# A decoder-layer kernel on eight cores: start-up reordered, and all later conditioning blocks read between the u and k tiles

**Profile.** How to read it: one execution, slowest core, us unless ns; L and a number is a source line. 1 busy time by engine, 2 the same in 40 slices (tenths; PEclk the granted TensorE clock), 3 DMA queues, 4 the chain that set the end, 5 groups by cost and what they waited for, 6 DMA issues and landing times.

```text
span 1094.6 us, 16520 instructions; the slowest of 8 cores (1079.6 to 1094.6 us)
## 1 busy us (share of the span) xinstructions
PE 1004.2 (92%) x6381; PEld 673.3 (62%) x6381; DVE 808.0 (74%) x1362; ACT 610.6 (56%) x914; POOL 157.4 (14%) x262
## 2 busy tenths in 40 slices
PE   1779997899989989999998889999999999999998
PEld 0457775676766766777887654455555555555543
DVE  7646342598987789698674369888888888888877
ACT  1423224598866586423225345377777777776762
POOL 3222221232222310011335300000000000000000
PEclk9888998999989999999999889699999999999998
DMA  9999984999988977664676999999999999999991
GB/s 277 305 312 306 317 258 140 326 327 322 323 313 269 334 291 271 233 217 143 220 222 215 296 336 335 331 332 338 327 340 326 327 345 322 337 332 326 343 334 64
DMA packets 89230, 318.39 MB, mean 291 GB/s; under 512 B 12136, under 2 KB 12600, under 8 KB 88304
## 3 DMA queue, kind: packets, MB, share of 16 engines
q1 hardware_dynamic: 54112, 191.61, 52.8%
q0 software_dynamic: 34720, 125.46, 34.7%
q10 hardware_dynamic: 320, 0.26, 0.1%
HBM read 315.91 MB, written 1.38 MB: 290 GB/s over the span
## 4 chain that ended last, share of the span: by engine, by line
PE 56%; DMA 20%; DVE 16%; ACT 5%; issue 3%; SPq 0%; ACTq 0%; DVEq 0%
PE psb L779 10%; PE psb L780 9%; PE psb L1472 8%; PE psb L1474 7%; PE psb L1473 7%; DMA raw<-wst 7%; PE psb L464 5%; DMA adr<-ada 5%; DVE wlo L430 5%; DMA rawr<-wst 4%; DMA rawm<-wst 3%; ACT whi L426 3%; PE psb L1543 1%; DVE stats L522 1%; PE psb L1538 1%
## 5 line engine op out<-in xcount | busy, mean ns | idle before, releaser
L430 DVE TENSOR_TENSOR wlo<-raw,whi 128x1024 fp32r<-128x1024 f32 x95 | 115.5, 1222 | 100.8 <-ACT whi L426 100.2
L443 POOL DMA_DIRECT2D adr<-ada x200 | 107.3, 543 | 388.6 <-PE psb L464 327.5
L426 ACT ACTIVATE whi<-raw 128x1024 fp32r<-128x1024 f32 x95 | 100.4, 1061 | 85.6 <-DMA raw<-wst 42.1
L464 PE MATMUL psb<-adr,scT 128*32 128x512 f32 x768 | 103.7, 632 | 40.2 <-DMA adr<-ada 35.0
L779 PE MATMUL psb<-xhi,whi 128*128 128x256 f32 x400 | 127.1, 318 | 7.2 <-DVE xlo L598 6.7
L430 DVE TENSOR_TENSOR wlo<-rawx,whi 128x1024 fp32r<-128x1024 f32 x100 | 118.6, 1222 | 15.0 <-ACT whi L426 14.9
L779 PEld LDWEIGHTS psb<-xhi,whi 128*128 128x128 f32 x400 | 77.1, 193 | 68.0 <-issue 55.0
L426 ACT ACTIVATE whi<-rawx 128x1024 fp32r<-128x1024 f32 x100 | 102.9, 1057 | 25.5 <-DMA rawx<-wst 14.6
L780 PE MATMUL psb<-xhi,whi 128*128 128x266 f32 (+1 forms) x400 | 116.3, 291 | 0.0
L780 PE MATMUL psb<-xlo,whi 128*128 128x266 f32 (+1 forms) x400 | 115.9, 290 | 0.0
L780 PE MATMUL psb<-xhi,wlo 128*128 128x266 f32 (+1 forms) x400 | 115.7, 289 | 0.0
(11 more groups left out here) (332 smaller groups left out, 1914.9 us busy)
## 6 DMA issues: line engine op xcount, KB each, us to landing
adr<-ada POOLq DMA_DIRECT2D x200, 512.0 KB, 8.2
rawx<-wst SPq DMA_DIRECT2D x100, 512.0 KB, 18.9
raw<-wst SPq DMA_DIRECT2D x95, 512.0 KB, 8.8
rawr<-wst SPq DMA_DIRECT2D x68, 512.0 KB, 18.7
rawp<-wst SPq DMA_DIRECT2D x36, 512.0 KB, 18.1
rawn<-wst SPq DMA_DIRECT2D x24, 512.0 KB, 18.6
rawm<-wst SPq DMA_DIRECT2D x24, 512.0 KB, 18.1
xrow<-x SPq DMA_DIRECT2D x4, 1024.0 KB, 15.3
```

Source lines behind the costliest of these rows:

```text
L426: nc.scalar.activation(whi[W_SLOT[g]][:, :], raw[RAW_SLOT[g]][:, :], ACT.Copy).then_inc(S("w_hi"), 1)
L430: nc.vector.tensor_tensor(wlo[W_SLOT[g]][:, :], raw[RAW_SLOT[g]][:, :], whi[W_SLOT[g]][:, :].bitcast(F32), ALU.subtract).then_inc(S("w_lo" ...
L443: e.dma_start(adr[ADA_SLOT[n]][:, :, :].rearrange("p k n -> p (k n)"), a["ada"][n]).then_inc(S(f"adr{ADA_SLOT[n]}"), 16)
L464: mm = nc.tensor.matmul(ps[4][32 * j:32 * j + 32, :], scT[:, k, c0:c0 + 32], adr[ADA_SLOT[n + j // 2]][:, j % 2, :], start=k < 4 and m <= ...
```

**Starting point.**

| what | before |
|---|---|
| time, median of 3 runs | 1095.59 us (1093.54 to 1173.19) |
| the profiled execution's own time | 1096.45 us |
| its span | 1094.6 us (the eight cores: 1079.6 to 1094.6) |
| TensorE busy | 1004.2 us (92%) |
| VectorE busy | 808.0 us (74%) |
| ScalarE busy | 610.6 us (56%) |
| bytes moved | 318.39 MB, mean 291 GB/s |
| chain that ended last | PE 56%, DMA 20%, DVE 16%, ACT 5%, issue 3% |

**Task.**

```python
mod = (jax.nn.silu(c) @ w_ada + b_ada).reshape(bsz, N_MOD, 1, D_MODEL)
shift1, scale1, gate1, shift2, scale2, gate2 = (mod[:, i] for i in range(N_MOD))
h = _layer_norm(x) * (1 + scale1) + shift1
q, k, v, f_logit, u = jnp.split(h @ w_in, cuts, axis=-1)
logf = log_sigmoid(f_logit + b_f)
att = attend(q, k, v, logf)              # prompt: causal; sample: 16 cached pages and the new rows
ssm, h_re, h_im = _s5(u, h0, ...)        # bu = u @ bb, with bb = k(lambda) * b; scan; gelu; GLU
mix = concatenate([att, ssm]) @ w_o
x = _layer_norm(ALPHA * x + (1 + gate1) * mix, ln1_g, ln1_b)
h2 = _layer_norm(x) * (1 + scale2) + shift2
m = square(relu(h2 @ w_up)) @ w_down     # D_FF = 8192
x = _layer_norm(ALPHA * x + (1 + gate2) * m, ln2_g, ln2_b)
```

**Modification.**

1. The 64 later conditioning calls all lie in slots 12 to 32 (`ada_plan`); the eight of the V stage are gone. What waited for them waits for the end of the list now: `v_keep` for `ada_used`, and the first cached page (`page_load`) for the last q slot.
2. The order of tiles changes: tiles 10 to 14 were k, u, u, k, u and are u, k, u, u, k, so that the last u tile is tile 13 in place of 14.
3. At the start ScalarE normalizes the sample rows (`sample_sums`, `sample_root`, `sample_rows`), which VectorE did last; their transposes come before those of the fourth block of rows. VectorE computes the lambda series in slot 0 in place of ahead of the rows, and the gain, the powers and the input matrix of the SSM in earlier slots.
4. The first halves of the first three tiles are multiplied in two rounds, four row blocks of the weight each, and the third weight block has a buffer of its own.
5. Five early conditioning calls, in place of eight, come ahead of the first tile, and the others are placed anew; the SSM's pairs start in slot 11 in place of 12.
6. In a slot, the work of the pairs comes ahead of the split of a u tile on ScalarE and VectorE.

```diff
@@ -62,7 +62,7 @@
 LN2 = math.log(2.0) - LN1
 
-KINDS = "kkkkuuufuukuukukk"
+KINDS = "kkkkuuufuuukuukkk"
 KHEAD = [4, 5, 6, 7, 0, 1, 2, 3]
 UT, FT_, KT_ = ([c for c, x in enumerate(KINDS) if x == y] for y in "ufk")
 VT_ = range(17, 25)
@@ -92,13 +92,13 @@
 KB = 8
 ADA2 = len(ADA_ORDER) - ADA1
 CPAD = 2 * ADA2 - 2
-BEFORE = 8
-ADA_EARLY = [(0, 2), (0, 5), (0, 7), (1, 2), (1, 5), (1, 7), (2, 2), (2, 5)]
-ADA_EARLY += [(g, k8) for g in range(3, 8) for k8 in (3, 7)] + [(8, 1), (8, 3), (8, 6), (9, 0), (9, 2), (9, 4)]
-ADA_EARLY += [(10, 1), (10, 4), (10, 7), (11, 2)]
-SUM_AT = {(1, 5): 2, (2, 7): 3, (5, 3): 4, (7, 3): 5, (8, 6): 6, (9, 7): 7, (11, 6): 8}
+BEFORE = 5
+ADA_EARLY = [(0, 3), (0, 3), (1, 3), (0, 5), (0, 7), (1, 4), (1, 6), (1, 7), (2, 4), (2, 5), (2, 6)]
+ADA_EARLY += [(g, k8) for g in range(3, 8) for k8 in (3, 7)] + [(8, 1), (8, 3), (8, 5), (8, 7), (9, 1), (9, 3)]
+ADA_EARLY += [(10, 1), (10, 4), (10, 7), (11, 0)]
+SUM_AT = {(2, 3): 1, (1, 7): 2, (2, 7): 3, (5, 3): 4, (7, 3): 5, (8, 5): 6, (9, 5): 7, (11, 3): 8}
 assert BEFORE + len(ADA_EARLY) == 4 * ADA1
-OFFS_AT, GAIN_AT = (2, 0), (7, 5)
+OFFS_AT, GAIN_AT = (2, 4), (6, 5)
 EXPS = [1, 2, 3, 4, 5, 6, 7, 8, 16, 32, 64]
@@ -133,10 +133,13 @@
 RAWN0 = RAWM0 + NRAWM
 RAWP0 = RAWN0 + NRAWN
 RAWA = RAWP0 + NRAWP
+RAWE = RAWA + 3
 
 def raw_slot(g):
     wo = [0, 1, 2] + [RAWR0 + i for i in (2, 3, 4, 5)] + [RAWN0 + i for i in range(NRAWN)]
+    if g == 2:
+        return RAWE
     if g < Q0:
         return g % 2
     if g < Q1:
@@ -161,7 +164,7 @@
 def ada_plan():
     at = []
-    for slots, n, per in ((range(12, Q0 - 1), 56, 2), (range(Q1 + 1, Q1 + 9), 8, 1)):
+    for slots, n, per in ((range(12, Q0 - 1), 64, 2),):
         places = [(g, k8) for g in slots for k8 in (1, 3, 5, 7)]
         at += [places[(i - i % per) * len(places) // n] for i in range(n)]
     assert len(at) == (NADA - 8 * ADA1) // 2
@@ -175,7 +178,7 @@
 NADAQ = 8 * ADA1 + 2 * sum(g < Q0 for g, _ in ADA_AT)
 ADA_SLOT = [ADA_RING1[a % len(ADA_RING1)] if a < 8 * ADA1 else
             (NADR + NADR1, 0, 1, 2, 3, 4, 5)[(a - 8 * ADA1) % 7] if a < NADAQ else
-            (4, 5)[a - NADAQ] if a < NADAQ + 2 else (0, 1, 2, NADR + NADR1)[a % 4] for a in range(NADA)]
+            None for a in range(NADA)]
 NPG, NPGX = 13, 10
 ADA_SLOT += [(0, 1, 2, NADR + NADR1 if n < 12 else NADR + 6)[n % 4] for n in range(PAGES)] + [n % NPG for n in range(PAGES)]
 ADA_COUNT, ADA_BEFORE = ring_use(ADA_SLOT)
@@ -187,10 +190,12 @@
 NB3 = 4
 XU_MORE = 0
 PAIRS = {}
-PAIR0 = 12
+PAIR0 = 11
 for _n in range(GP):
     _g = PAIR0 + _n * (Q0 - PAIR0) // GP
     PAIRS[_g] = PAIRS.get(_g, 0) + 1
+def PAIR_K8(g):
+    return (4, 7) if g == PAIR0 else (2, 6)[:len(PAIRS[g])]
 PAIRS = {g: range(sum(PAIRS[x] for x in PAIRS if x < g), sum(PAIRS[x] for x in PAIRS if x <= g)) for g in PAIRS}
 
...
@@ -436,8 +444,6 @@
         def ada_load(e, n):
-            if NADAQ + 2 <= n < NADAQ + 6:
-                e.wait_ge(S("w_lo"), Q1)
             if ADA_BEFORE[n] is not None:
                 e.wait_ge(S("ada_used"), ADA_BEFORE[n] + 1)
             e.dma_start(adr[ADA_SLOT[n]][:, :, :].rearrange("p k n -> p (k n)"), a["ada"][n]).then_inc(
@@ -528,6 +534,35 @@
             nc.vector.tensor_scalar(src[0:r, :], src[0:r, :], mv[0:r, 0:1], rstd[0:r, 1:2], ALU.subtract,
                                     ALU.mult).then_inc(S("x_n"), 1)
+        def sample_sums(e, own):
+
+            e.wait_ge(S("xu_in4"), 16)
+            own(nc.scalar.activation(sjunk[:, :], xrow[4][:, :], ACT.Copy, accum_out=srow[:, 0:1]))
+            own(nc.scalar.activation(srow[:, 1:2], srow[:, 0:1], ACT.Copy, scale=-1.0 / D))
+            own(nc.scalar.activation(sjunk[:, :], xrow[4][:, :], ACT.Square, bias=srow[:, 1:2], accum_out=srow[:, 2:3]))
+
+        def sample_var(e):
+
+            e.wait_ge(S("act_own"), 3)
+            V.tensor_scalar(srow[:, 3:4], srow[:, 2:3], 1.0 / D, EPS, ALU.mult, ALU.add).then_inc(S("s_var"), 1)
+
+        def sample_root(e, own):
+
+            e.wait_ge(S("s_var"), 1)
+            own(nc.scalar.activation(srow[:, 3:4], srow[:, 3:4], ACT.Sqrt))
+
+        def sample_inv(e, own):
+
+            e.wait_ge(S("act_own"), 4)
+            own(V.reciprocal(srow[:, 4:5], srow[:, 3:4]))
+            V.tensor_tensor(srow[:, 5:6], srow[:, 1:2], srow[:, 4:5], ALU.mult).then_inc(S("s_var"), 1)
+
+        def sample_rows(e, own):
+
+            e.wait_ge(S("s_var"), 2)
+            own(nc.scalar.activation(xrow[4][:, :], xrow[4][:, :], ACT.Identity, scale=srow[:, 4:5],
+                                     bias=srow[:, 5:6]))
+
         def norm_std(e, t):
             r = XROWS[t]
             e.wait_ge(S("x_var"), t + 1)
@@ -535,14 +570,14 @@
         def turn_rows(e, t):
+            if t == 4:
+                e.wait_ge(S("act_own"), 5)
+                for k in range(KC):
+                    mm = nc.tensor.transpose(ps[6][:, k * NQ:k * NQ + NQ], xrow[4][0:NQ, k * P:k * P + P],
+                                             ident[0:NQ, 0:NQ])
+                mm.then_inc(S("s_t"), 1)
+                return
             e.wait_ge(S("x_n"), t + 1)
-            if t == 4:
-                e.wait_ge(S("x_val"), 13)
-                for k in range(KC):
-                    mm = nc.tensor.transpose(ps[0][:, k * NQ:k * NQ + NQ], xrow[4][0:NQ, k * P:k * P + P],
-                                             ident[0:NQ, 0:NQ])
-                mm.then_inc(S("x_t"), 1)
-                return
             for q in range(4):
                 i = 4 * t + q
                 if i >= 4:
@@ -554,9 +589,9 @@
         def keep_rows(e, t):
             if t == 4:
-                e.wait_ge(S("x_t"), 17)
-                nc.scalar.activation(xv[:, :, SEQ:NR_], ps[0][:, 0:KC * NQ].rearrange("p (k n) -> p k n", n=NQ),
-                                     ACT.Copy).then_inc(S("x_val"), 1)
+                e.wait_ge(S("s_t"), 1)
+                nc.scalar.activation(xv[:, :, SEQ:NR_], ps[6][:, 0:KC * NQ].rearrange("p (k n) -> p k n", n=NQ),
+                                     ACT.Copy).then_inc(S("s_val"), 1)
                 return
             for q in range(4):
                 e.wait_ge(S("x_t"), 4 * t + q + 1)
...
@@ -573,7 +609,8 @@
         def modulate(e, own, j):
-            e.wait_ge(S("x_val"), 17)
+            e.wait_ge(S("x_val"), 16)
+            e.wait_ge(S("s_val"), 1)
             e.wait_ge(S("ada_m"), j + 1)
             ks = slice(4 * j, 4 * j + 4)
             sv, sh, sl = xv[:, ks, SEQ:NR_], xhi[:, ks, SEQ:NR_], xlo[:, ks, SEQ:NR_]
...
@@ -769,7 +806,7 @@
             if s == 0 and c in VT_[0:2]:
                 e.wait_ge(S("q_row"), c - VT_[0] + 1)
             w_ready(e, g)
-            for k8 in range(8):
+            for k8 in k8s:
                 k = 8 * s + k8
                 if c == 0:
                     e.wait_ge(S("m_lo"), k + 1)
...
@@ -930,7 +964,7 @@
             nc.scalar.activation(vsT[:, h, :], vT[h % 2][:, SEQ:], ACT.Copy)
             if h == 0:
                 e.wait_ge(S("q_t"), 2)
-                e.wait_ge(S("ada_used"), NADAQ + 2)
+                e.wait_ge(S("ada_used"), NADA)
             if h >= 4:
                 e.wait_ge(S("p_o"), h // 2 - 1)
                 e.wait_ge(S("v_out"), 16 * (h // 2 - 1))
@@ -1295,6 +1329,7 @@
         def page_load(e, n):
             if n == 0:
                 e.wait_ge(S("idx"), 1)
+                e.wait_ge(S("w_lo"), Q1)
             s, last = ADA_SLOT[NADA + n], ADA_BEFORE[NADA + n]
             if n < PAGES + NADR or n >= PAGES + NPG:
                 if last is not None and last < NADA:
...
@@ -1746,9 +1781,8 @@
                     e.wait_ge(S("D_pre"), 1)
                     e.dma_start(dk_d.rearrange("h k s -> k h s"), pre[:, :, :]).then_inc(S("dk_st"), 16)
                 ada_load(e, n)
-                if n == NADA - 5:
-                    e.wait_ge(S("u_row"), GP)
-                    e.dma_start(brow[:, :], a["bada2"]).then_inc(S("brow"), 16)
+            e.wait_ge(S("u_row"), GP)
+            e.dma_start(brow[:, :], a["bada2"]).then_inc(S("brow"), 16)
             for n in range(PAGES):
                 page_load(e, n)
                 if n == 3:
@@ -1801,23 +1835,32 @@
         @block.scalar
         def _(e):
+            own = Own(e, S("act_own"))
             e.wait_ge(S("c0_in"), 16)
             e.wait_ge(S("dve_own"), 1)
             nc.scalar.activation(scT[:, :, CPAD:CPAD + 2], cT[:, :, :], ACT.Silu).then_inc(S("silu"), 1)
-            for t in range(5):
-                norm_std(e, t)
-                if t in (2, 3):
-                    keep_rows(e, t - 2)
+            norm_std(e, 0)
+            norm_std(e, 1)
+            keep_rows(e, 0)
+            sample_sums(e, own)
+            norm_std(e, 2)
+            sample_root(e, own)
+            keep_rows(e, 1)
+            norm_std(e, 3)
+            sample_rows(e, own)
+            keep_rows(e, 2)
+            keep_rows(e, 4)
+            keep_rows(e, 3)
+            w_high(e, 0)
             ada_part(e, 0)
```

(124 more changed lines are left out.)

**Forecast.** Up to about 400 us TensorE and block transfers at some 330 GB/s were taken to share the limit, the V stage being TensorE's; 8 + 4 + 3 = 15 us won gave 1080 us, range 1062 to 1096 us.

**Outcome.** Change in run time: +1.6%.

| | time, median | ratio to the kernel before, 95% interval |
|---|---|---|
| before | 1096.11 us | 1 |
| changed | 1113.37 us (1110.81 to 1120.05) | 1.0158 [1.0135, 1.0181] |

The account below looks back on a forecast made before the run.

Parts of the forecast that it names:

- the V stage: V stage, bound by TensorE: eight conditioning calls leave it, each about 1.0 us of TensorE, so it loses 8 us.
- the u and k tiles: u and k tiles: the eight calls arrive with 16 blocks, 8.4 MB, mostly fitting into idle DMA time; 4 us won.
- the start: Start: first tiles begin perhaps 10 us sooner, mostly waited out again at the early conditioning calls; 3 us stay.
- 34 us of idle DMA: Between 140 and 200 us and between 320 and 400 us: DMA shares of 0.53 to 0.88 leave 34 us idle.
- the 26 us of added blocks: u and k tiles: 16 added blocks, 8.4 MB, take 26 us of transfers at 330 GB/s.
- the holes: Idle DMA stretches between 140 and 400 us, 34 us in all; 30 us of them taken as closed.
- The other side: Holes between 320 and 400 us stay, TensorE waits for most of 26 us; about 1103 us, no separate chance given.
- VectorE's trees: Between 320 and 400 us: said to set the pace, so that in the slower case the holes there don't close.

**Why the prediction was wrong.**

It said 1080 us, 15 us faster, as a sum of three terms: 8 us from the V stage, 4 us from the u and k tiles, 3 us from the start. It came out 17 us slower, 1113.4 us against 1096.1 us, ratio 1.0158 [1.0135, 1.0181]. Measured in the same terms, mean of the eight cores, the start gave 2.7 us and the V stage 5.6 us, and the u and k tiles took 25.2 us more.

**The main cause.** The change moves 16 conditioning blocks, 8.4 MB, out of the V stage, where the DMA engines were busy for only 0.60 of the time even with these blocks, into the u and k tiles, which already ran near the pace of the transfers. Between slots 13 and 34 the kernel before moved 309 GB/s at a DMA share of 0.91, the changed one 314 GB/s at 0.94 (slowest cores), and the stretch grew from 222 to 247 us (mean of the eight cores). Shown by trials: with the eight calls put back into the V stage and all else as changed the kernel took 1089.1 us, ratio 0.990, and 219 us for the stretch; with only the eight calls moved in the kernel before, 1123.3 us, ratio 1.025, and 252 us. And with every block read to seven eighths, so that 64 calls read as much as 56, the stretch was 17 us shorter whether two calls stood at each place, as in both kernels (247 to 230 us), or each at its own (240 to 223 us), and the times went from a ratio of 1.016 to about 0.996 and from 1.009 to 0.990. Taken off one after the other from the changed kernel, single places shorten the stretch by 7 us (247 to 240), the bytes by 17 us (240 to 223), and the eight calls themselves by 7 us (223 to 216). So the bytes are the largest part of the loss and not all of it. (A smaller block also comes round its ring of buffers sooner; no run parts that from the rate, but the kernels with single calls and whole blocks kept the DMA engines at a share of 0.97 and 0.98.) These stretches come from one profiled execution of each kernel, on several chips.

On the rate the Trainium skill (HBM Reference, Specifications (TRN2) and the paragraph under it) says that the two cores of a memory domain share its bandwidth, and gives each some 358 GB/s when both stream. The trace stays below that: 330 to 345 GB/s in its fullest slices, and 320 GB/s at a share of 0.97 over these tiles in the kernel with 64 single calls. The measured rate is the one to reckon with here.

**The u and k tiles, the step that failed.** The prediction forecast 4 us won here, and 25 us were lost. It counted 34 us of idle DMA between 140 and 400 us and took 30 us of it as closed by the change, so that the 26 us of added blocks would fit in. On the profiled cores (5 before, 6 after) the shares of those five stretches, 0.75, 0.53, 0.68, 0.79 and 0.88, became 0.88, 0.71, 0.72, 0.92 and 0.99, which leaves 2.4 + 5.8 + 5.6 + 3.2 + 0.4 = 17 us idle: 17 us were closed, not 30. From 80 to 140 us new ones opened: shares of 0.99, 0.94 and 0.95 became 0.89, 0.83 and 0.87, 5.8 us more idle. What remained for the added blocks was 11 us, not 30. In the stretch from slot 13 to 34 itself the idle part only went from 0.09 of 225 us, 20 us, to 0.06 of 246 us, 15 us.

**Why the holes didn't close.** In part this is shown. Each slot has four places for a call, a quarter of a slot apart, and the calls stand two at a place. With 56 calls the places in use lie 3 quarters apart, with 64 they lie 2 or 3 apart, and after a gap of 2 the second call can wait for its block; the longest such wait is 4.0 us. With each of the 64 calls at a place of its own the stretch shrank by 7 us and the DMA share rose to 0.97, so this is a part of the loss and not the main one. The rest is argued: an idle share isn't room by itself. The blocks pass through a ring of seven buffers and a place with two calls uses four of them, so the transfers can run only a few blocks ahead into a quiet stretch. With 16 of the 128 later blocks cut short, 7.9 MB less, the ratio fell by 0.9 points (1.016 to 1.007); with 8.4 MB taken evenly from all blocks it fell by 2 points (to 0.996). That fits the same picture, in which a saving at one call isn't stored for the next. No run had a deeper ring.

**TensorE's work, a term that the sum left out.** The prediction took 8 us out of the V stage and didn't put them into the u and k tiles, though it called TensorE over nine tenths busy there. The omission is real: between slots 13 and 34 TensorE's busy time rose by 15 us (207.7 to 223.1, mean of the cores), 10 us of it in conditioning matmuls, beside 17 us more of waits for blocks (6 to 24). But it wasn't this work that had to go first: with the matmuls of eight calls cut from 512 to 64 columns the changed kernel took 1115.5 us, ratio 1.0154, nothing less, and TensorE's waits for blocks rose from 24 to 29 us. Once the bytes were out of the way the work showed: 64 single calls with seven eighths of the bytes took 6.7 us more in this stretch than 56 whole ones. The granted clock was 0.96 over the stretch after the change and 0.98 before, on the slowest cores; what that cost was not measured apart.

**The V stage.** Eight us were predicted and 5.6 us came, mean of the cores; with only the calls moved in the kernel before, 6.2 us. Part of the rest became waiting: on core 6, the slowest, TensorE waited 4.4 us for ScalarE's exponentials of the prompt scores, which had waited up to 8.8 us for VectorE's maxima, and cores 0 and 3 waited 3.4 and 4.3 us there. These two still gained; core 6, where the granted clock fell to 0.83 from 480 to 520 us, won nothing (125.4 us before and 126.1 us after between slots 50 and 66). The direction held, with under three quarters of the size. In the next rows, the last 114 us before slot 66, of core 6 after and then of core 5 before (length, busy us of TensorE, its weight loads, VectorE, ScalarE and GpSimd, granted clock, DMA share, GB/s):

```profile
472.00:586.00 114.00, 109.63 (x940) 92.81 (x938) 87.65 (x184) 35.03 (x75) 16.26 (x18) 0.94 0.42 134
```

```profile
459.00:573.00 114.00, 113.53 (x1003) 91.42 (x1002) 88.50 (x185) 34.62 (x74) 26.52 (x33) 1.00 0.60 197
```

Before, the DMA share here was 0.60, so there was room for the blocks where they were.

**The start.** Three us were predicted; slot 13 was reached 2.7 us sooner. But the route was another. The first tile's block was ready 6 us sooner and the third's 10 us, and then slot 3 came 10 us later (85.0 against 74.7 us, mean of the cores), because the lambda series and the gain, taken off the way ahead of the rows, now stood on VectorE around the split of slot 3's block: on core 6 ScalarE had its high part ready at 71.1 us, and VectorE split it at 83.5 us. Below, VectorE in the changed kernel: the last small steps of the series, the split of slot 3, and the gain behind it; then TensorE, idle for 9.5 us until VectorE's next result.

```profile
83.32 0.19 DVE L682 TENSOR_TENSOR prm<-prm 128x32 f32<-128x32 f32 x1
83.55 1.23 DVE L438 TENSOR_TENSOR wlo<-raw,whi 128x1024 fp32r<-128x1024 f32 x1
84.69 0.18 DVE L687 TENSOR_TENSOR prm<-prm 128x32 f32<-128x32 f32 x1
```

```profile
89.67 0.20 PE L710 MATMUL psb<-totl,cons 16*16 16x8 f32 x2 [9.48 <-DVE modT L508]
```

The kernel lost some 12 us up to slot 10 and regained them at slot 11, where TensorE no longer waits for the SSM's input matrix. That the start brings 3 us because early gains are waited out again was right by its sum, by luck, and wrong by its reason. The new start and order without the moved calls gave 1%, 11 us on the slowest core and 7 us in the mean of the cores, which is more than the 3 us.

**The other side.** The prediction named this outcome as its strongest rival: the later holes stay, TensorE waits for most of the 26 us, about 1103 us, which by its own terms allows some 19 us of waits where the stretch grew by 25 us. It gave the right stage and the right resource, but put VectorE's trees as the reason, and they were not: VectorE left the chain of that stretch altogether. The forecast rested on 30 us of closed holes, and no row measured that number.

**What to carry to other kernels.**

Before work with its own transfers is moved into another stage, compare the DMA share and the bytes per microsecond of the two stages, not only their TensorE time. Here the stage at a share of 0.91 and 309 GB/s grew by 25 us for 8.4 MB and eight calls more, while the stage at 0.60 gave back 5.6 us for losing them. Idle transfer time is room only if the buffers let the loads run ahead into it: count how many blocks the ring holds beyond those of one place, and look at the shortest gap between uses, not the mean. Where a change bundles a reordering and a move, time each alone: here one was worth -1% and the other +2.5%.

**What the runs showed of the hardware that was not expected.**

- Cutting 7.9 MB as 16 whole blocks, with the calls in twos, shortened the stretch by 5 us (247.3 to 242.0), cutting 8.4 MB evenly from all 128 blocks by 17 us (to 229.9).
- With single calls the transfers kept 319 and 320 GB/s at a share of 0.98 and 0.97 over more than 200 us while two queues fed them, SyncE's with weights and GpSimd's with conditioning blocks. The Trainium skill (DMA: Bandwidth & Descriptors, Issuing engines are not separate DMA queues) says that transfers issued from different engines run on the same 16 DMA engines and interleave. The traces agree: with 7.9 MB more on GpSimd's queue the whole stage, weights included, took 241 us in place of 217 us at the same total rate.
- Cutting matmul columns in a stretch that transfers pace took 5.6 us off TensorE's busy time, added 5.6 us to its waits (24 to 29, mean of the cores) and left the stretch as it was (247.3 and 247.4 us).
